# Key projections of head pairs 1 to 3 made in their own block pair, with two root rows, in a hybrid encoder layer on 8 cores

## The edit

In pairs 6 to 2 the six key groups of head pairs 1 to 3 (three for each half) are taken out of the fills of the pair in front and put at the head of the fills of the pair itself, in order of head pair. The plan empties the fills up to a head pair's keys ahead of its first score, if they were not yet placed (`need`). A first score waits for the keys of its own head pair only. The root rows of the halves alternate between two places, so that a root row waits for the half before the last one; the value row VE and the mask MKA move to make room, and the statistics tile ST is packed closer. The order within the first half of a pair's fills, which had a form of its own for c = 0, is that of the others.

```diff
--- before.py
+++ after.py
@@ -64,16 +64,21 @@
     return sum(1 for i in range(k) if is_last(i))
 
 
+
+KEYS_LATE = (6, 5, 4, 3, 2)
+
+
+def late_keys(s):
+    return [[(("k_mm", 2 * (7 - s) + c, pr, part), 0.5) for part in range(4)] for pr in range(1, 4) for c in range(2)]
+
+
 def projections(s):
     out = []
     for c in (2 * (7 - s), 2 * (7 - s) + 1):
         v = [[(("v_mm", h, par, part), 0.5) for part in range(4)] for h in (2 * c, 2 * c + 1) for par in range(2)]
-        k = [[(("k_mm", c, pr, part), 0.5) for part in range(4)] for pr in range(4)]
+        k = [[(("k_mm", c, pr, part), 0.5) for part in range(4)] for pr in range(1 if s in KEYS_LATE else 4)]
         q = [(("q", c, part), 0.5) for part in range(4)]
-        if c == 0:
-            out += v + [[(("rbc", c), 0.6)]] + k + [q]
-        else:
-            out += [v[0], v[1], [(("rbc", c), 0.6)], v[2], v[3], q] + k
+        out += [v[0], v[1], [(("rbc", c), 0.6)], v[2], v[3], q] + k
         if c >= 12 and c < 15:
             out += [[(("pause", c), 10.0)]]
     return out + [[(("v0", s), 0.3)], [(("vrow", s) if s < 7 else ("vlast", s), 0.3)], [(("xf", s), 0.5)]]
@@ -98,7 +103,7 @@
 
 def phase_fills(s):
     if s > 0:
-        return projections(s - 1)
+        return (late_keys(s) if s in KEYS_LATE else []) + projections(s - 1)
     return pooled()
 
 
@@ -298,6 +303,15 @@
                 break
 
 
+    def need(self, name):
+
+        while any(item[:-1] == name for item, _, _ in self.parts):
+            item, w, _ = self.parts.pop(0)
+            self.plan.add(item)
+            self.spent += w
+        self.plan.flush()
+
+
 def make_plan():
     plan = Plan()
     start_plan(plan)
@@ -316,6 +330,8 @@
             elif not step(k):
                 continue
             elif kind in ("val", "score", "sig", "loc", "e"):
+                if kind == "score" and part == 0 and STEPS[k][2] == 0 and STEPS[k][1] > 0 and STEPS[k][0] in KEYS_LATE:
+                    phases.need(("k_mm", 2 * (7 - STEPS[k][0]) + 1, STEPS[k][1]))
                 plan.items.append((kind, k, part))
                 if kind == "val" and part == 3 and is_last(k):
                     plan.items.append(("o_out", sequence(k)))
@@ -470,9 +486,10 @@
         FT = sb("FT", [128, 3 * 4608], F16)
         MS = sb("MS", [128, 9856], BF16)
         CST = sb("CST", [128, 130], BF16)
+        MKA = sb("MKA", [128, 128], BF16)
         IDF = sb("IDF", [128, 128], F32)
         GC = sb("GC", [128, 25], F32)
-        ST = sb("ST", [128, 128], F32)
+        ST = sb("ST", [128, 112], F32)
         Z = [st.enter_context(nc.psum_tensor("Z%d" % i, [128, 1024], F32)) for i in range(2)]
         PX = st.enter_context(nc.psum_tensor("PX", [128, 1024], F32))
         BGA = st.enter_context(nc.psum_tensor("BG", [128, 1024], F32))
@@ -506,10 +523,9 @@
         F = [FT[:, k * 4608:(k + 1) * 4608].rearrange("p (t w) -> p t w", t=9) for k in range(3)]
         QT2 = [MS[:, k * 1024:(k + 1) * 1024].rearrange("p (a t) -> p a t", a=4) for k in range(2)]
         VZ = MS[:, 2048:2560].bitcast(F16)
-        RBC = [FT[:, 12800:13824].bitcast(F32)] + [MS[:, 2560:3584].bitcast(F32)] * 15
+        RBC = [MS[:, at:at + 1024].bitcast(F32) for at in (2560, 6936)] * 8
         LV = MS[:, 4096:4608].bitcast(F16)
-        VE = MS[:, 6936:7448].bitcast(F16)
-        MKA = MS[:, 3584:3712]
+        VE = MS[:, 3584:4096].bitcast(F16)
         MKB = MS[:, 8960:9856].rearrange("p (a b t) -> p a b t", a=2, b=2)
         R1 = [MS[:, at:at + 512].bitcast(F32) for at in (4608, 8448)]
         YS = MS[:, 5120:5376]
@@ -529,12 +545,12 @@
         TT = GT.bitcast(F16)
         TTR = TT[:, 0:520].rearrange("p (r t) -> p r t", r=4)
         SSQ = [ST[:, 2 * i:2 * i + 2] for i in range(4)]
-        ROOT = [ST[:, 64 + 2 * h:66 + 2 * h] for h in range(32)]
+        ROOT = [ST[:, 48 + 2 * h:50 + 2 * h] for h in range(32)]
         V0C = [ST[:, 16:20], ST[:, 20:24]]
         HSS = ST[:, 24:28]
         HRT = ST[:, 32:36]
         TMP = ST[:, 40:48]
-        HALF = ST[:, 48:56]
+        HALF = ST[:, 28:32]
 
         BIGR = BIG[:, :].bitcast(F32).rearrange("p (r x) -> p r x", r=4)
         xs = [BIGR[:, :, at:at + 256] for at in (0, 4096, 256, 4352)]
@@ -813,7 +829,7 @@
                 elif kind == "roots_out":
                     e.wait_ge(s_root, 32)
                     e0.dma_start(out=rscr.rearrange("s p j -> p s j"),
-                                 in_=ST[:, 64:128].rearrange("p (s j) -> p s j", s=8)).then_inc(d_rs, 16)
+                                 in_=ST[:, 48:112].rearrange("p (s j) -> p s j", s=8)).then_inc(d_rs, 16)
                 elif kind == "u_begin":
                     wait_fill(e, "k_mm", 15, 3)
                     for k in range(8):
@@ -1202,11 +1218,11 @@
                     s, pr, t = STEPS[k]
                     n = 4 * k + a
                     z = Z[n % 2]
-                    if pr == 0 and t == 0 and a == 0:
+                    if t == 0 and a == 0:
                         c = 2 * (7 - s) + 1
                         wait_out(e, "q", c)
-                        for i in range(4):
-                            wait_out(e, "k_mm", c, i)
+                        wait_out(e, "k_mm", c - 1, pr)
+                        wait_out(e, "k_mm", c, pr)
                     e.wait_ge(s_f, n - 1)
                     add = t == 0
                     if add:
@@ -1424,8 +1440,8 @@
                     e.wait_ge(s_bg, f + 1)
                     if c > 1:
                         for pr in range(4):
-                            wait_out(e, "k_mm", c - 1, pr)
-                        wait_out(e, "q", c - 1)
+                            wait_out(e, "k_mm", c - 2, pr)
+                        wait_out(e, "q", c - 2)
                     e0.activation(out=RBC[c].rearrange("p (h t two) -> p h two t", h=2, two=2),
                                   in_=bank[:, :].rearrange("p (h two t) -> p h two t", h=2, two=2),
                                   func=AF.Copy).then_inc(out_sem, 1)
@@ -1501,7 +1517,8 @@
                     if m < 14:
                         e.wait_ge(d_yp[m % 2], 16 * ((15 - m) // 2))
                     else:
-                        e.wait_ge(s_fix, 7)
+                        for pr in range(4):
+                            wait_out(e, "k_mm", 15, pr)
                     e0.activation(out=Y2[m % 2], in_=bank[:, :], func=AF.Copy).then_inc(out_sem, 1)
                 elif kind == "o_out":
                     q = item[1]
```

## The program it belongs to

```python
def rms_norm(x, g):
    xf = x.astype(jnp.float32)
    y = xf * lax.rsqrt(jnp.mean(xf * xf, axis=-1, keepdims=True) + EPS)
    return (y * g.astype(jnp.float32)).astype(x.dtype)
...
    for start in range(0, s_len, Q_BLOCK):
        end = start + Q_BLOCK
        qb = q[:, start:end]
        kb = k[:, :end]
        vb = v[:, :end]
        z = jnp.einsum('bqhd,bkhd->bhqk', qb, kb,
                       preferred_element_type=jnp.float32) * scale
        t_idx = start + jnp.arange(Q_BLOCK)
        s_idx = jnp.arange(end)
        mask = s_idx[None, :] < t_idx[:, None]
        log_fail = jnp.where(mask, jax.nn.log_sigmoid(-z), 0.0)
        after = lax.cumsum(log_fail, axis=3, reverse=True) - log_fail
        log_a = jax.nn.log_sigmoid(z) + after
        a = jnp.where(mask, jnp.exp(log_a), 0.0)
        outs.append(jnp.einsum('bhqk,bkhd->bqhd', a.astype(v.dtype), vb))
...
        hn = rms_norm(h, g_mix_pre[i])
        proj = hn @ w_in[i]
        u = proj[..., :POOL_WIDTH]
        q, k, v = jnp.split(proj[..., POOL_WIDTH:], 3, axis=-1)
...
        y_pool = pool_mixer(u, w_pool[i], pool_scale[i])
        o_sb = stick_breaking_attention(q, k, v)
...
        h = h + rms_norm(mix, g_mix_post[i])
        m = rms_norm(h, g_mlp_pre[i]) @ w_up[i]
        m = jnp.square(jax.nn.relu(m)) @ w_down[i]
        h = h + rms_norm(m, g_mlp_post[i])
```

## Baseline

| | |
|---|---|
| time, median of 3 runs | 1700.97 us (1700.9 to 1701.19) |
| the profiled execution | 1698.42 us |
| its span, slowest core (5) | 1696.9 us; all cores 1691.0 to 1696.9 |
| mean granted TensorE clock | 0.961 to 0.971 |
| TensorE (PE) busy | 1538.1 us, 91% |
| VectorE (DVE) busy | 1174.5 us, 69% |
| ScalarE (ACT) busy | 1028.7 us, 61% |
| GpSimd (POOL) busy | 339.5 us, 20% |

### Its profile

How to read it: one execution, slowest core, us unless ns; L and a number is a source line. 1 busy time by engine, 2 the same in 40 slices (tenths; PEclk the granted TensorE clock), 3 DMA queues, 4 the chain that set the end, 5 groups by cost and what they waited for, 6 DMA issues and landing times.

```text
span 1696.9 us, 40814 instructions; the slowest of 8 cores (1691.0 to 1696.9 us)
## 1 busy us (share of the span) xinstructions
PE 1538.1 (91%) x14472; PEld 850.5 (50%) x14472; DVE 1174.5 (69%) x1946; ACT 1028.7 (61%) x1457; POOL 339.5 (20%) x521
## 2 busy tenths in 40 slices
PE   4998999998898898978879999699999999999997
PEld 2544444443444443434434434466666666666664
DVE  3357788989999999999998877634444444444344
ACT  4567778878888887878787877423333333333332
POOL 2112221322333313323332111201010011101010
PEclk9999999999999899999979988699999999999999
DMA  8973333253242324232255344272222222222221
GB/s 229 213 168 80 79 72 86 79 95 86 60 72 65 77 47 85 47 59 34 35 119 124 80 136 133 97 198 83 71 71 85 71 90 95 83 71 80 76 77 51
DMA packets 94789, 155.20 MB, mean 91 GB/s; under 512 B 22528, under 2 KB 65152, under 8 KB 92544
## 3 DMA queue, kind: packets, MB, share of 16 engines
q1 hardware_dynamic: 72768, 109.71, 20.3%
q0 software_dynamic: 21824, 42.87, 16.0%
HBM read 182.80 MB, written 29.39 MB: 125 GB/s over the span
## 4 chain that ended last, share of the span: by engine, by line
PE 72%; DVE 8%; issue 8%; ACT 8%; DMA 2%; POOL 1%; SPq 1%; DVEq 0%; ACTq 0%; POOLq 0%
PE BG L1324 14%; PE Z L1338 13%; PE PX L1297 7%; PE Z L1223 7%; PE BG L1087 5%; PE BG L1074 5%; ACT FT L1547 4%; PE PX L1364 3%; PE PX L1041 3%; DVE MS L1754 2%; PE BG L1149 2%; PE PX L1256 2%; PE PX L1262 2%; PE Z L1216 2%; PE BG L1101 1%
## 5 line engine op out<-in xcount | busy, mean ns | idle before, releaser
L1547 ACT ACTIVATE FT<-Z 128x1024 f16<-128x1024 f32 x576 | 570.8, 1030 | 137.1 <-PE PX L1297 83.6
L1297 PE MATMUL PX<-FT,BIG 128*64 128x256 f16 x2304 | 246.6, 300 | 16.7 <-DVE FT L1769 5.7
L1324 PEld LDWEIGHTS BG<-MS,BIG 128*128 128x128 bf16 x4096 | 241.0, 98 | 27.6 <-issue 1.4
L1324 PE MATMUL BG<-MS,BIG 128*128 128x128 bf16 x4096 | 251.8, 220 | 1.1 <-DVE MS L1706 1.1
L1613 ACT ACTIVATE MS<-BG 128x512 f32<-128x512 f32 x128 | 76.5, 598 | 287.4 <-PE BG L1324 286.8
L1223 PE MATMUL Z<-MS,BIG 64*128 64x256 bf16 x2304 | 218.5, 284 | 27.1 <-ACT FT L1547 26.5
L956 POOL COPY MS<-MS 128x4 f16<-128x4 f16 x112 | 116.6, 1041 | 568.0 <-DVE MS L1754 567.8
L1754 DVE TENSOR_TENSOR_SCAN MS<-PX,MS 128x520 f16<-128x520 f16 x144 | 178.0, 1236 | 51.3 <-PE PX L1256 49.2
L1297 PEld LDWEIGHTS PX<-FT,BIG 128*64 128x64 f16 x2304 | 113.2, 114 | 146.4 <-issue 128.9
L1840 DVE TENSOR_TENSOR FT<-MS 128x512 bf16<-128x512 f32 x64 | 44.3, 693 | 187.7 <-ACT MS L1613 187.7
L1223 PEld LDWEIGHTS Z<-MS,BIG 64*128 64x128 bf16 x2304 | 87.9, 96 | 148.2 <-issue 126.0
(11 more groups left out here) (181 smaller groups left out, 2310.9 us busy)
## 6 DMA issues: line engine op xcount, KB each, us to landing
BIG<-xkp SPq DMA_DIRECT2D x64, 512.0 KB, 4.7
FT<-g_post SPq DMA_DIRECT2D x47, 512.0 KB, 4.1
wuscr<-w_up POOLq DMA_DIRECT2D x32, 256.0 KB, 4.9
wdscr<-w_down POOLq DMA_DIRECT2D x32, 256.0 KB, 4.4
BIG<-wuscr SPq DMA_DIRECT2D x2, 4096.0 KB, 18.4
BIG<-wdscr SPq DMA_DIRECT2D x2, 4096.0 KB, 20.3
BIG<-xtp POOLq DMA_DIRECT2D x14, 512.0 KB, 9.4
XT<-xtp POOLq DMA_DIRECT2D x14, 512.0 KB, 8.9
```

What stands on the lines that cost most here:

```text
L1297: inst = e0.matmul(OB[lo:hi, :], lhsT=FVP[pr][:, at + lo:at + hi], rhs=F[k % 3][:, slot, hh * 256:(hh + 1) * 256], start=(t == 0 and part ...
L1324: inst = e0.matmul(BG[r % 2][:, i * 128:(i + 1) * 128], lhsT=WUP[:, kc, (4 * q + i) * 128:(4 * q + i + 1) * 128], rhs=hnT[b % 2][:, kc, :] ...
L1547: e0.activation(out=F[k % 3][:, 1 + 2 * a:3 + 2 * a, :].rearrange("p j (h t) -> p j h t", h=2), in_=Z[n % 2][:, :].rearrange("p (h j t) -> ...
```

## Measured

Change in run time: +0.61%.

The changed kernel is slower: 1711.62 us (median; 1708.79 to 1712.34) against 1700.93 us for the kernel before on the same chip, a ratio of 1.0061 (95% interval 1.0044 to 1.0079). In some executions of these kernels the cores of one die show a lower granted clock and take some per cent longer; no time or ratio given here has them in.

The account below looks back on a forecast made before the run. TensorE was taken to set the pace in pair 7's steps, VectorE and TensorE to be near their limits in pair 2. Terms -10 + 7 - 1 gave about -4 us: 1697.5 us, range 1691 to 1705.

Parts of the forecast that it names:

- Pair 7 gives 9 to 11 us for six key groups that leave it: Pair 7's steps, TensorE limiting: 48 key matmuls leaving take 11.6 us; 9 to 11 us counted as gain, as transfers may lag.
- In pairs 6 to 3 what leaves equals what arrives, so they cost nothing: Fills of pairs 6 to 3: six key groups leave and six arrive in each, so no net change was counted.
- Pair 2 pays 5 to 8 us: Pair 2, VectorE and TensorE near limits: six added groups bring 4.1 us VectorE, 11.6 us TensorE; growth 5 to 8 us.
- The relaxed wait of the first score and the second row of roots give 1 us: Five pairs' starts: perhaps 0.5 us each from the relaxed wait; second root row avoids a barely visible wait; 1 us in all.
- The strongest way to the other side: Second-half value matmuls wait on TensorE for their transfer: pair 7 gains only 4 us, pair 2 pays 9, about 1706 us.

## Afterwards

### Why the prediction was wrong

The prediction was 1697.5 us (1691 to 1705), 4 us faster; the kernel took 1711.62 us, 10.7 slower.

**Main cause.** "Late keys" are the six groups of key matmuls of head pairs 1 to 3 that the change makes one block pair later. They made both slots of the tokens free at once, so four 512 KB loads went out within some 4 us in the steps of pair 7, and a 64 KB store of finished rows queued among them took 8.7 us instead of 2.7. The rows had one buffer, so ScalarE's next square waited 7.6 us for the store, and TensorE, in order behind it, 7.7. With a second buffer for those rows in pairs 7 and 6 and nothing else altered, the changed kernel took the time of the kernel before (ratio 1.0000, 0.9989 to 1.0011, for 1.0061 without); in the kernel before the same buffer was worth nothing (0.9999, 0.9990 to 1.0009). The steps that carry pair 6's projections took 75.6 us with it, for 85.4 without (76.5 in the kernel before). Holding the loads back until that store had landed did not help: the block of loads met the next store, and the wait there was 12.5 us. The second buffer takes away the loss and no more: the 4 us of gain that were forecast do not come, as pair 3 (3.9 us) and pair 2 (4.7) use up the lead.

**Pair 7 gives 9 to 11 us for six key groups that leave it.** Right, or a little high: at the scan of pair 7's third step (a step has one such VectorE instruction) the changed kernel was ahead by 7.5 us (median of eight cores, 2 to 13), and with the second buffer in both kernels by 9.3. Of this the stall took 7.6.

**In pairs 6 to 3 what leaves equals what arrives, so they cost nothing.** This is the step that failed. It compared work, and the work is indeed equal; but the groups at the head of a pair's projections also say when slots are freed and where the other projections fall. Pair 6 became 8.9 us longer through the loads. Pair 3 became 3.0 us longer: TensorE waited 3.60 us for a root that GpSimd makes, because the matmul that spreads this root came one gap of the plan sooner and a copy held GpSimd for 4.26 us. With that matmul put back a gap (and the loads held back), the interval between two steps' scans there went from 9.6 to 5.7 us and the pair got about 2 us back. With the loads held back alone, the copy took 0.51 us on two of the eight cores: TensorE did not wait there, and pair 3 took 127.2 us, for 132.0 to 133.7 on the others and 129.8 in the kernel before. So without that wait the pair would have been no longer, but shorter. Pairs 5 and 4 did come out even (91.6 for 91.8, 110.1 for 110.9).

**Pair 2 pays 5 to 8 us.** Nearly right: 4.6 us. Late keys in pair 2 alone cost it 5.2 us, and the pair in front gave nothing back for the six groups that it lost: 130.8 us for 129.8, with 7.3 us of waits for GpSimd's roots.

**The relaxed wait of the first score and the second row of roots give 1 us.** Nothing that can be measured: with them and without late keys the ratio was 1.0007 (0.9992 to 1.0021). A gain of 1 us lies within that interval, so this term is neither shown nor refuted.

**The strongest way to the other side: value matmuls of the second half wait for their transfer.** The transfers were the right suspect and the wait was the wrong one. No value matmul stood for its tokens; what stood was a small store in the other direction, through a buffer that none of the rows ahead of the prediction names. The kernel before shows the dependence: ScalarE waits for that store three times there, 3.6 us at most. The store that it waited 3.6 us for was itself quick, 1.6 us from issue to landing, and was only queued late:

```profile
yscr<-MS SPq DMA_DIRECT2D x1, 64.0 KB, 1.6
```

What remains open: whether loads spread further apart, with the one buffer, would give the same as the second buffer; it wasn't tried. What keeps the store's first packet back for 4.5 us behind its issue is open too. The first scan, 4 to 6 us earlier with late keys, begins up to 7.5 us apart on the cores of one execution, so the gain of pair 7 is known to some 2 us only.

### What to carry to other kernels

When work moves in a plan that all engines walk in order, equal work on both sides does not make the move free: list which buffers its last instruction frees, what transfers that lets go, and what else is in flight then. Look above all for a small store whose rows have a single buffer: here a burst of loads held it up, a second buffer hid that at no cost, and delaying the loads only changed which store was hit. And an engine off the limit (GpSimd, 19% busy) can still hold the path where work that needs its result moves one gap of the plan forward.

### What the runs showed of the hardware

- A 64 KB store from the SyncE queue landed in 2.7 us with little else in flight and in 8.7 us among five loads of 512 KB from two queues, with the DMA engines fully busy; behind a block of such loads it took 13.8 us, and ScalarE waited 12.5 us for it. In the case of 8.7 us no packet of its queue moved from 130.42 to 134.9 us, while the loads' queue moved 451; from 136 to 138 us the two moved 256 and 277.
- GpSimd's copy of four columns (128x4) took 0.20 us in the quickest cases, mostly beside a VectorE instruction that reads PSUM (as at 498.08 us on core 3 after), and 4.26 us beside an unbroken row of VectorE's tensor_tensor instructions with both inputs in SBUF; it ended at 492.24 us, as the last of them ended (492.18). On that core 13 of the 112 such copies took over 2 us. The length isn't fixed by the row alone: with the token loads held back behind the store, the copy began 0.2 us into the same row of instructions on cores 0 and 3 and took 0.51 and 4.26 us. What decides between the two is not shown. The Trainium skill, "SBUF — State Buffer", section "Who interferes with whom", says that a VectorE instruction with two SBUF inputs contends with a GpSimd instruction that reads SBUF, and that the ports they share are held exclusively. The trace agrees, and shows more than one instruction's wait: the copy outlasted nine of them.
- TensorE's clock fell with the stall and came back behind it. In the 10 us ahead, where TensorE was busy 8.70 us, the granted clock was 1.00 of full speed. In the 8.78 us from the store's issue to the next square of core 3 after, with TensorE busy 1.65 us, it was 0.81, a mixture of 2.4 and 1.2 GHz. In the 3.8 us after that square it was 0.50, 1.2 GHz, though TensorE was busy again: six matmuls of 512 columns took 2.74 us there (140.33), and 1.47 us ahead of the stall (127.08). From 147 us on it was 1.00 again. So the stall cost more than its own length:

```profile
130.42:139.20 8.78, 1.65 (x13) 0.62 (x12) 4.87 (x10) 1.17 (x4) 1.31 (x3) 0.81 1.06 134
119.00:129.00 10.00, 8.70 (x73) 3.89 (x72) 6.41 (x12) 5.31 (x9) 1.49 (x3) 1.00 0.03 7
139.20:143.00 3.80, 3.22 (x10) 1.03 (x11) 0.00 (x0) 3.32 (x6) 1.20 (x2) 0.50 1.06 197
147.00:152.00 5.00, 4.09 (x36) 1.82 (x36) 3.38 (x7) 2.78 (x6) 0.08 (x1) 1.00 0.41 117
```
